# Mixture-of-experts biases of a hybrid decoder layer: b2 moved from a pass over all tokens into the expert blocks, b1 and b2 in one bias tile

## The chip, the cores and the metric

The kernel runs on 1 core of one Trainium2 chip. The metric is device time in microseconds (us), lower is better. TensorE multiplies matrices from SBUF into the 8 banks of PSUM; VectorE (DVE), ScalarE (ACT) and GpSimd (POOL) work on SBUF and PSUM; SyncE (SP) mostly issues DMAs.

## The reference, cut to what matters

One decoder layer over 512 tokens of width 1024, float32: RMSNorm and an input projection, MoBA attention beside gated linear attention, an output projection, then a top-4-of-32 mixture of experts, a gated per-layer embedding (PLE) and a final norm. The change touches the biases of the experts:

```python
def clamped_swiglu(hid):
    x_glu = jnp.minimum(hid[..., ::2], SWIGLU_LIMIT)
    x_lin = jnp.clip(hid[..., 1::2], -SWIGLU_LIMIT, SWIGLU_LIMIT)
    return x_glu * jax.nn.sigmoid(SWIGLU_ALPHA * x_glu) * (x_lin + 1.0)
...
    def expert_block(args):
        xb, e = args
        hid = xb @ w1[e] + b1[e]
        return clamped_swiglu(hid) @ w2[e] + b2[e]

    y = lax.map(expert_block, (x_rows, block_expert)).reshape(n_rows, D)
    return jnp.zeros_like(h).at[row_tok].add(y * row_gate[:, None])
```

`w1` is 32 x 1024 x 2048, `w2` 32 x 1024 x 1024, `b1` 32 x 2048 and `b2` 32 x 1024. A token's result is the sum over its four experts of gate times (hidden rows times w2, plus b2).

## The kernel before, in words

The order of every engine is written out by hand, in one program for each engine, with semaphores between them. Until about 360 us the kernel does the projections, the attentions and the output projection. A short stretch then computes the router's choice, the tables of which token goes to which row of which expert block, and the PLE projection (`ple_tile`, line 1045). From about 415 to 1565 us the experts run, and from there to 1655 us the tail: the results of the experts are gathered and added, the PLE gate is multiplied, and the final norm is stored.

An expert block has room for `CAP` = 96 rows (tokens). There is one for each of the 32 experts, and more when an expert has more than 96 tokens; in this run there are 32. POOL gathers the block's rows `XG` with an indirect DMA (line 547), TensorE transposes them (`turn_x`, line 1065), and they are split into an upper and a lower part, `XTh` and `XTl`, in the rounded type fp32r. The weights come in 12 chunks of 1 MB for each expert (`load_chunk`, issued on SP into a ring of 6 slots). ScalarE writes a chunk's upper part into `HL` (line 710) and VectorE the rest (line 1418), in a ring of 4. TensorE multiplies upper by upper, upper by rest and rest by upper: 12 matmuls of 512 columns for each chunk (`w1_chunk`, line 1077, and `w2_chunk`, line 1102). Chunks 0 to 3 and 6 to 9 are w1, and 4, 5, 10 and 11 w2. The two halves of the hidden width are staggered: while TensorE runs one half, VectorE and ScalarE clamp, take the sigmoid and multiply the other.

PSUM banks 0 and 1 hold the first half of the hidden rows, 2 and 3 the second, 4 and 5 the output of the block, which ScalarE moves out in two copies (`store_y`, line 769) and stores to `y_rows` in DRAM. `yr_out` says that the copies are done.

The bias b1 is added by TensorE (`add_b1`, line 1086): `BB` holds b1 of all experts as upper part and rest, and `sel` is a tile of ones and zeros which picks expert e. `BB` is 128 partitions by 1024: partitions 0 to 63 hold the upper part and the rest of b1 for one quarter of columns in each half, 64 to 127 the same for the other quarter. One bias matmul reads partitions 0 to 63 and the other 64 to 127. ScalarE builds `sel` for each block from a column of `pair` (`choose_bias`, line 761).

The bias b2 is not part of an expert block. For each token the sum over its experts of gate times b2 is one product: `Gd` (512 tokens by 32 experts, lines 1409 and 1410) is transposed (line 1058) and moved out to `GT` (line 739). After the last block TensorE multiplies `GT` by `b2s` in float32 (line 1149: 8 matmuls, each of which the profile counts as two passes), and VectorE adds the result to the residual `H` (line 1512). Then `add_experts` (line 1503) adds gate times each of the 16 gathered tiles of `y_rows` (16 indirect DMAs on POOL, line 562).

## Time and profile before

| | us |
|---|---|
| median of 3 runs (lowest, highest) | 1657.01 (1656.49, 1660.24) |
| the profiled execution | 1657.01 |
| its span, first to last instruction | 1655.2 |
| TensorE busy (matmuls) | 1570.3 (95%) |
| TensorE busy (weight loads) | 1063.3 (64%) |
| VectorE busy | 1267.8 (77%) |
| ScalarE busy | 985.6 (60%) |
| POOL busy | 126.9 (8%) |
| HBM read and written | 455.30 MB, 27.13 MB; 291 GB/s over the span |

Busy is the time in which an engine had an instruction at work, overlapping ones counted once. In the rows below PE is TensorE's matmul side and PEld its weight loads, which run beside the matmuls. Matmuls are pipelined and their ends are modelled, so the distance between starts tells more than the length of one. A row of the timeline merges equal instructions that follow one another: "x4" with 1.08 us is four instructions from the start of the first to the end of the last. What stands in brackets is the idle time ahead and what ended it; "issue" means nothing that the profile shows. ACTq and SPq are instructions that issue DMAs.

### The profile page before, as it was taken

How to read it: one execution, taken by the hardware profiler on the slowest of the kernel's cores; microseconds unless marked ns; L12 is line 12 of the kernel's file. 1: busy time of each engine (PE TensorE's matmuls, PEld its weight loads, DVE VectorE, ACT ScalarE, POOL GpSimd, SP SyncE). 2: the span in 40 equal slices, each digit the busy share in tenths (PEclk: the TensorE clock that was granted, in tenths of full speed). 3: DMA queues.
4: the chain of work that ended last, by engine and by line, in shares of the span. 5: the costliest groups of instructions: out<-in, count | busy, mean ns of one | idle time of the engine just before them, and what ended most of it. 6: DMA issues, size and time to landing. Idle time of an engine off the chain costs nothing.

```text
span 1655.2 us, 19957 instructions
## 1 busy us (share of the span) xinstructions
PE 1570.3 (95%) x6909; PEld 1063.3 (64%) x6909; DVE 1267.8 (77%) x1038; ACT 985.6 (60%) x881; POOL 126.9 (8%) x114
## 2 busy tenths in 40 slices
PE   5999899975999999999999999999999999999987
PEld 3887555552666666666666666666666666666533
DVE  4413233336699999999999999999999999999663
ACT  5422222222677777777777777777777777777411
POOL 4000000002020000000000000000000000000060
PEclk9999788977999999999999999999999999999989
DMA  4128300044899999999999999999999999999671
GB/s 158 52 101 291 125 13 6 8 167 137 288 388 373 373 377 385 376 368 370 372 379 376 384 368 366 366 385 379 380 372 368 371 373 386 378 375 370 233 279 51
DMA packets 132689, 482.83 MB, mean 292 GB/s; under 512 B 9235, under 2 KB 9782, under 8 KB 132662
## 3 DMA queue, kind: packets, MB, share of 16 engines
q1 hardware_dynamic: 121222, 444.04, 72.1%
q0 software_dynamic: 6112, 21.52, 4.0%
q10 hardware_dynamic: 5328, 16.91, 2.6%
q8 instruction: 17, 0.28, 0.1%
q14 instruction: 10, 0.08, 0.0%
HBM read 455.30 MB, written 27.13 MB: 291 GB/s over the span
## 4 chain that ended last, share of the span: by engine, by line
PE 92%; DVE 2%; issue 2%; ACT 1%; DMA 1%; POOL 0%; ACTq 0%; SPq 0%; POOLq 0%; DVEq 0%
PE ps L1077 43%; PE ps L1102 22%; PE ps L908 8%; PE ps L923 4%; PE ps L1171 3%; PE ps L1086 2%; PE ps L968 1%; PE ps L1065 1%; PE ps L1109 1%; PE ps L1045 1%; PE ps L990 1%; DMA XG<-f_rows,tokix 1%; PE ps L1149 1%; PE ps L942 1%; PE ps L980 1%
## 5 line engine op out<-in xcount | busy, mean ns | idle before, releaser
L1418 DVE TENSOR_TENSOR HL<-W,HL 128x2048 fp32r<-128x2048 f32 x384 | 872.8, 2287 | 68.2 <-ACT HL L710 62.3
L710 ACT ACTIVATE HL<-W 128x2048 fp32r<-128x2048 f32 x384 | 734.7, 1915 | 208.0 <-PE ps L1077 115.2
L1077 PE MATMUL ps<-HL,XTh 128*96 128x512 f32 x2048 | 562.5, 396 | 3.4 <-DVE XTl L1414 2.0
L1077 PEld LDWEIGHTS ps<-HL,XTh 128*96 128x96 f32 x2048 | 323.9, 162 | 134.5 <-DVE HL L1418 2.3
L1077 PE MATMUL ps<-HL,XTl 128*96 128x512 f32 x1024 | 320.1, 393 | 0.0
L1102 PE MATMUL ps<-HL,HIDTh 128*96 128x512 f32 x1024 | 282.3, 397 | 2.5 <-issue 2.5
L1102 PEld LDWEIGHTS ps<-HL,HIDTh 128*96 128x96 f32 x1024 | 160.2, 161 | 80.3 <-issue 17.5
L1077 PEld LDWEIGHTS ps<-HL,XTl 128*96 128x96 f32 x1024 | 164.9, 161 | 70.8
L1102 PE MATMUL ps<-HL,HIDTl 128*96 128x512 f32 x512 | 159.4, 392 | 0.0
L547 POOL DMA_INDIRECT XG<-f_rows,tokix x33 | 64.4, 1953 | 1032.2 <-PE ps L1065 1031.9
L1102 PEld LDWEIGHTS ps<-HL,HIDTl 128*96 128x96 f32 x512 | 82.2, 160 | 35.1
L1215 DVE TENSOR_TENSOR PWl<-wst,PWh 128x1024 fp32r<-128x1024 f32 x24 | 29.6, 1242 | 71.8 <-ACT PWh L597 71.1
L923 PE MATMUL ps<-wst,actT 128*128 128x512 f32 x128 | 69.7, 689 | 7.2 <-DVE H L1267 6.7
L1302 DVE SCALAR_TENSOR_TENSOR M<-dist,ps 128x128 f32<-128x128 f32 (+3 forms) x32 | 15.6, 487 | 76.7 <-PE ps L968 76.6
L743 ACT ACTIVATE HIDTh<-ps 128x384 fp32r<-128x384 f32 x64 | 31.6, 493 | 53.6 <-PE ps L1109 53.6
L658 ACT ACTIVATE M<-M,nmax 128x128 f32<-128x128 f32 (+3 forms) x32 | 17.9, 561 | 76.3 <-DVE nmax L1305 76.3
L1171 PE MATMUL ps<-wpg,actT 128*128 128x512 f32 x128 | 57.1, 605 | 0.7 <-ACT actT L828 0.7
L754 ACT ACTIVATE XTh<-ps 128x768 fp32r<-128x768 f32 x32 | 26.1, 815 | 50.1 <-PE ps L1086 38.7
L923 PEld LDWEIGHTS ps<-wst,actT 128*128 128x128 f32 x128 | 25.5, 212 | 44.1 <-issue 44.1
L601 ACT ACTIVATE W<-ps 128x512 f32<-128x512 f32 x20 | 11.9, 595 | 67.6 <-PE ps L908 67.6
L1439 DVE TENSOR_TENSOR HIDr<-T,SIG 96x512 f32<-96x512 f32 x64 | 44.1, 689 | 5.0
L1427 DVE TENSOR_SCALAR T<-ps 96x512 f32<-96x512 f32 x64 | 43.6, 681 | 1.4 <-PE ps L1086 1.4
(237 smaller groups left out, 1374.6 us busy)
## 6 DMA issues: line engine op xcount, KB each, us to landing
W<-in_w_dram SPq DMA_DIRECT2D x384, 1024.0 KB, 8.5
wst<-in_w_in_dram SPq DMA_DIRECT2D x6, 2048.0 KB, 8.0
y_rows<-actT ACTq DMA_DIRECT2D x32, 384.0 KB, 6.1
y_rows<-M SPq DMA_DIRECT2D x1, 8064.0 KB, 41.5
H<-in_x_dram SPq DMA_DIRECT2D x8, 512.0 KB, 6.4
wst<-in_w_out_dram SPq DMA_DIRECT2D x2, 2048.0 KB, 16.7
wpg<-in_w_ple_gate_dram SPq DMA_DIRECT2D x2, 2048.0 KB, 9.6
f_rows<-M ACTq DMA_DIRECT2D x4, 512.0 KB, 2.9
```

Source lines behind the costliest of these rows:

```text
L547: pool.indirect_dma_start(XG[:], None, f_rows, bass.IndirectOffsetOnAxis(ap=tokix[:, b:b + 1].bitcast(U32), axis=0)).then_inc(xg_in, 16)
L710: act.activation(HL[:, k % HRING, 0], w_slot(k), ACT.Copy).then_inc(w_hi, 1)
L743: act.activation(HIDTh[:, 4 * h:4 * h + 4], ps[:, 2 * h, 0:4 * CAP].rearrange("p (f j) -> p f j", f=4), ACT.Copy).then_inc(hth_out, 1)
L908: last = pe.matmul(ps[:, g % 4], l, r, start=(c == 0 and m == 0), stop=(c == NC - 1 and m == 2))
L923: last = pe.matmul(ps[:, 3], actT[:, c, t * P:(t + 1) * P], wst[:, n, c], start=(c == 0), stop=(c == NC - 1))
L1077: last = pe.matmul(ps[0:CAP, 2 * h + n], xt[:, c], HL[:, s, part, cc * 1024 + n * 512:cc * 1024 + (n + 1) * 512], start=(c == 0 and xt is ...
L1086: last = pe.matmul(ps[0:CAP, 2 * h + n], sel[rows, :], BB[rows, h * 512:(h + 1) * 512], start=False, stop=True)
L1102: last = pe.matmul(ps[0:CAP, 4 + n], ht[:, f], HL[:, s, part, ff * 1024 + n * 512:ff * 1024 + (n + 1) * 512], start=(f == 0 and ht is HIDT ...
L1171: last = pe.matmul(ps[:, 2 + 2 * (t % 2) + n], actT[:, c, t * P:(t + 1) * P], wpg[:, n, c], start=(c == 0), stop=(c == NC - 1))
L1418: dve.tensor_tensor(HL[:, k % HRING, 1], w_slot(k), HL[:, k % HRING, 0].bitcast(F32), ALU.subtract).then_inc(w_lo, 1)
L1427: dve.tensor_scalar(t1, ps[0:CAP, 2 * h:2 * h + 2, 0:512:2], LIMIT, None, ALU.min).then_inc(glu_min, 1)
L1439: dve.tensor_tensor(HIDr[:, h * 512:(h + 1) * 512], T2[:], SIG[:], ALU.mult).then_inc(hid_ready, 1)
```

## The change

`b1` and `b2` are put side by side in one tile: `BB` is now 64 partitions by 3072 columns. Partitions 0 to 31 hold the upper part, 32 to 63 the rest; columns 0 to 2047 are b1, 2048 to 3071 are b2. `sel` and `pair` shrink to 64 partitions. The b1 matmuls read all 64 partitions of `sel` and another part of the columns of `BB` each. A new function `add_b2` starts the accumulation of banks 4 and 5 with b2 of the block's expert, ahead of the w2 matmuls, so that each row of `y_rows` has its bias when the gate multiplies it. `Gd`, `GT`, `b2s`, the float32 b2 matmuls and VectorE's adds go.

```diff
-        b1raw = actT[:].rearrange("p c n -> p (c n)")[:, 0:D]
+        b12raw = actT[:].rearrange("p c n -> p (c n)")[0:2 * NE, 0:3 * D]
...
-            b1_v = b1[0].rearrange("e (h q n) -> e h q n", h=2, q=2)
-            for r in range(4):
-                act.dma_start(b1raw[r * NE:(r + 1) * NE, :].rearrange("e (h n) -> e h n", h=2), b1_v[:, :, r // 2, :]).then_inc(bias_in, 16)
-            act.dma_start(b2s[:], b2[0]).then_inc(b2_in, 16)
+            for i in range(2):
+                act.dma_start(b12raw[i * NE:(i + 1) * NE, 0:2 * D], b1[0]).then_inc(bias_in, 16)
+                act.dma_start(b12raw[i * NE:(i + 1) * NE, 2 * D:3 * D], b2[0]).then_inc(bias_in, 16)
...
-            act.activation(BB[:], b1raw, ACT.Copy).then_inc(bb_hi, 1)
-            act.wait_ge(gt_done, 1)
-            act.activation(GT[:], ps[0:NE, 4], ACT.Copy).then_inc(gt_out, 1)
+            act.activation(BB[:], b12raw, ACT.Copy).then_inc(bb_hi, 1)
...
-                    act.wait_ge(h1_done, b * 2)
-                act.activation(sel[:], pair[:, bass.ds(e, 1)].to_broadcast([P, CAP]), ACT.Copy).then_inc(sel_ready, 1)
+                    act.wait_ge(sel_used, b)
+                act.activation(sel[:], pair[:, bass.ds(e, 1)].to_broadcast([2 * NE, CAP]), ACT.Copy).then_inc(sel_ready, 1)
...
                 for n in range(2):
-                    rows = slice(n * 2 * NE, (n + 1) * 2 * NE)
-                    last = pe.matmul(ps[0:CAP, 2 * h + n], sel[rows, :], BB[rows, h * 512:(h + 1) * 512], start=False, stop=True)
+                    q = 2 * h + n
+                    last = pe.matmul(ps[0:CAP, q], sel[:], BB[:, q * 512:(q + 1) * 512], start=False, stop=True)
                 last.then_inc(h1_done, 1)
+
+            def add_b2(b, first=False):
+                if not first:
+                    pe.wait_ge(yr_out, b * 2)
+                for n in range(2):
+                    last = pe.matmul(ps[0:CAP, 4 + n], sel[:], BB[:, 2 * D + n * 512:2 * D + (n + 1) * 512], start=True, stop=False)
+                last.then_inc(sel_used, 1)
...
                 add_b1(b, 1)
+                add_b2(b, first)
                 w2_chunk(b, 0, 0, 10, chunks(b, 10))
...
-            dve.tensor_reduce(pair[:], ident[:].rearrange("p (j e) -> p e j", e=NE), AX.X, ALU.add).then_inc(pair_ready, 1)
+            dve.tensor_tensor(pair[:], ident[0:2 * NE, 0:NE], ident[0:2 * NE, NE:2 * NE], ALU.add).then_inc(pair_ready, 1)
...
-            link(dve.tensor_tensor(prod, oh, gate[:].rearrange("p t k -> p (t k)").unsqueeze(2).to_broadcast([P, A, NE]), ALU.mult))
-            dve.tensor_reduce(Gd[:], prod.rearrange("p (t k) e -> p t e k", k=TOPK), AX.X, ALU.add).then_inc(gd_ready, 1)
...
-            for r in (1, 3):
-                rows = slice(r * NE, (r + 1) * NE)
-                dve.tensor_tensor(BB[rows, :], b1raw[rows, :], BB[rows, :].bitcast(F32), ALU.subtract).then_inc(bb_ready, 1)
+            dve.tensor_tensor(BB[NE:2 * NE, :], b12raw[NE:2 * NE, :], BB[NE:2 * NE, :].bitcast(F32), ALU.subtract).then_inc(bb_ready, 1)
...
-            for t in range(NT):
-                dve.wait_ge(b2_done, t + 1)
-                dve.tensor_tensor(H[:, t], H[:, t], ps[:, B2_BANK[t]:B2_BANK[t] + 2].rearrange("p a n -> p (a n)"), ALU.add).then_inc(b2_added, 1)
-            dve.wait_ge(b2_added, NT)
```

TensorE in the body of the expert loop, from the last w1 matmuls of a block to its first w2 matmuls, before (line numbers are those of each kernel; `ps` is PSUM, and each row names the moving and the stationary tile):

```order
L1077 MATMUL ps<-HL,XTl 96x512 x2
L1077 MATMUL ps<-HL,XTh 96x512 x4
L1077 MATMUL ps<-HL,XTl 96x512 x2
L1086 MATMUL ps<-BB,sel 96x512 x2
L1091 REGISTER_ALU
L1102 MATMUL ps<-HL,HIDTh 96x512 [waits yr_out,htl_out,w_lo]
L1102 MATMUL ps<-HL,HIDTh 96x512 x3
L1102 MATMUL ps<-HL,HIDTl 96x512 x2
```

And of the change:

```order
L1063 MATMUL ps<-HL,XTl 96x512 x2
L1063 MATMUL ps<-HL,XTh 96x512 x4
L1063 MATMUL ps<-HL,XTl 96x512 x2
L1072 MATMUL ps<-BB,sel 96x512 x2
L1079 MATMUL ps<-BB,sel 96x512 [waits yr_out]
L1079 MATMUL ps<-BB,sel 96x512
L1084 REGISTER_ALU
L1091 MATMUL ps<-HL,HIDTh 96x512 [waits htl_out,w_lo]
L1091 MATMUL ps<-HL,HIDTh 96x512 x3
L1091 MATMUL ps<-HL,HIDTl 96x512 x2
```

The b1 pair stands where it stood; the b2 pair is new behind it, and the wait for `yr_out` has moved from the first w2 matmul to the first b2 matmul.

VectorE at the end of the tables and the start of the weight splits, before (`M` and `Gd` are the gates by token and expert, `HL` the split weights):

```order
L1408 CAST tokix<-ps 96x54 [waits tok_done,dve_step]
L1409 TENSOR_TENSOR M<-M,gate 128x512
L1410 TENSOR_REDUCE Gd<-M 128x128 [waits dve_step]
L1418 TENSOR_TENSOR HL<-W,HL 128x2048 [waits w_hi] x4
L1473 TENSOR_TENSOR BB<-actT,BB 32x1024 [waits bb_hi]
L1473 TENSOR_TENSOR BB<-actT,BB 32x1024
L1414 TENSOR_TENSOR XTl<-ps,XTh 128x768 [waits xh_ready]
```

And of the change:

```order
L1390 CAST tokix<-ps 96x54 [waits tok_done,dve_step]
L1398 TENSOR_TENSOR HL<-W,HL 128x2048 [waits w_hi] x4
L1451 TENSOR_TENSOR BB<-actT,BB 32x3072 [waits bb_hi]
L1394 TENSOR_TENSOR XTl<-ps,XTh 128x768 [waits xh_ready]
L1398 TENSOR_TENSOR HL<-W,HL 128x2048 [waits w_hi]
```

The two instructions on `Gd` are gone, and the two on `BB` have become one that is three times as long.

## Rows read from the trace of the kernel before

**Rows 1.** The page's chain that ended last, shares of the span by line
```profile
PE ps L1077 43%; PE ps L1102 22%; PE ps L908 8%; PE ps L923 4%; PE ps L1171 3%; PE ps L1086 2%; PE ps L968 1%; PE ps L1065 1%; PE ps L1109 1%; PE ps L1045 1%; PE ps L990 1%; DMA XG<-f_rows,tokix 1%; PE ps L1149 1%; PE ps L942 1%; PE ps L980 1%
```

**Rows 2.** Windows: stretch, busy us and count of each engine, PEclk, DMA share, GB/s
```profile
600.00:800.00 200.00, 200.00 (x922) 138.12 (x921) 188.56 (x129) 148.93 (x112) 10.45 (x6) 1.00 1.00 374
```

**Rows 3.** Waits, 450 to 1550 us: engine, line, releaser: us, times, longest
```profile
ACT HL L710 <- PE ps L1077: 101.7, 123, 1.5
...
SPq L377 <- DVE HL L1418: 864.5, 367, 13.0
```

**Rows 4.** Timeline of TensorE: start, us, engine, line, operation, count
```profile
837.34 1.16 PE L1102 MATMUL ps<-HL,HIDTh 128*96 128x512 f32 x4
...
853.65 1.08 PE L1077 MATMUL ps<-HL,XTh 128*96 128x512 f32 x4
854.57 0.62 PE L1077 MATMUL ps<-HL,XTl 128*96 128x512 f32 x2
855.12 0.47 PE L1086 MATMUL ps<-BB,sel 64*96 64x512 f32 x2
855.52 1.16 PE L1102 MATMUL ps<-HL,HIDTh 128*96 128x512 f32 x4
856.52 0.62 PE L1102 MATMUL ps<-HL,HIDTl 128*96 128x512 f32 x2
...
873.02 1.16 PE L1102 MATMUL ps<-HL,HIDTh 128*96 128x512 f32 x4
```

**Rows 5.** Groups by line: TensorE's b1 matmuls, and their weight loads
```profile
L1086 PE MATMUL ps<-BB,sel 64*96 64x512 f32 x128 | 30.1, 467 | 0.0
...
L1086 PEld LDWEIGHTS ps<-BB,sel 64*96 64x96 f32 x128 | 10.2, 156 | 24.8 <-issue 24.8
```

**Rows 6.** Timeline of TensorE's weight loads (PEld), tail of the expert loop
```profile
1565.34 0.29 PEld L1149 LDWEIGHTS ps<-b2s,GT 32*128 32x128 f32 x2 [0.39 <-issue]
1565.88 0.18 PEld L1149 LDWEIGHTS ps<-b2s,GT 32*128 32x128 f32 x1 [0.24 <-issue]
1566.31 0.18 PEld L1149 LDWEIGHTS ps<-b2s,GT 32*128 32x128 f32 x1 [0.24 <-issue]
```

**Rows 7.** Timeline of ScalarE, one expert block
```profile
863.16 1.06 ACT L769 ACTIVATE actT<-ps 96x512 f32<-96x512 f32 x2
```

**Rows 8.** ScalarE's DMA issues (ACTq), and the chain's gather of block 0
```profile
370.62 2.63 ACTq L723 DMA_DIRECT2D actT<-in_b_dram  x4
...
400.46 12.02 DMA XG<-f_rows,tokix
```

**Rows 9.** Timeline of VectorE ahead of the expert loop
```profile
391.40 0.68 DVE L1409 TENSOR_TENSOR M<-M,gate 128x512 f32<-128x512 f32 x1
...
393.08 8.89 DVE L1418 TENSOR_TENSOR HL<-W,HL 128x2048 fp32r<-128x2048 f32 x4
```

**Rows 10.** Timeline of POOL ahead of the expert loop
```profile
397.69 2.47 POOL L540 TENSOR_TENSOR rstd<-ss,mhalf 128x1 f32<-128x1 f32 x1
400.46 2.50 POOL L547 DMA_INDIRECT XG<-f_rows,tokix  x1 [0.29 <-POOL rstd L540]
414.40 0.93 POOL L547 DMA_INDIRECT XG<-f_rows,tokix  x1 [11.44 <-PE ps L1065]
```

**Rows 11.** Windows, as in rows 2, ahead of the loop and in the tail
```profile
397.00:421.00 24.00, 6.40 (x20) 4.52 (x21) 8.36 (x6) 3.51 (x5) 6.52 (x4) 0.51 0.78 257
1568.00:1588.00 20.00, 12.63 (x22) 5.54 (x21) 13.65 (x12) 1.40 (x3) 12.75 (x13) 0.51 0.83 303
```

**Rows 12.** The chain in the tail; POOL's fourth gather and its landing (DMA issues)
```profile
1565.41 11.14 PE ps L1149 x16
...
1581.79 1.30 DVE H L1503
...
1575.08 0.94 POOL L562 DMA_INDIRECT W<-y_rows,sloti  x1 [0.30 <-issue]
...
W<-y_rows,sloti POOLq DMA_INDIRECT x1, 5.9
```

More of the change, by code:

```diff
@@ L112, in hybrid_layer @@
         brow = sb("brow", [1, NE])
-        pair = sb("pair", [P, NE])
-        Gd = sb("Gd", [P, NT, NE])
+        pair = sb("pair", [2 * NE, NE])
         ss = sb("ss", [P, 8])
@@ L316, in hybrid_layer @@
         htl_out = sem("htl_out")
+        sel_used = sem("sel_used")
         gffn_in = sem("gffn_in")
@@ L1093, in w2_chunk @@
                     pe.wait_ge(htl_out, b * 2 + (h + 1))
-                    if h == 0 and first_block(b):
-                        pe.wait_ge(gt_out, 1)
-                    elif h == 0:
-                        pe.wait_ge(yr_out, b * 2)
                 for ff in range(2):
@@ L1102, in w2_chunk @@
                             last = pe.matmul(ps[0:CAP, 4 + n], ht[:, f], HL[:, s, part, ff * 1024 + n * 512:ff * 1024 + (n + 1) * 512],
-                                             start=(f == 0 and ht is HIDTh and part == 0), stop=(f == NC - 1 and ht is HIDTl))
+                                             start=False, stop=(f == NC - 1 and ht is HIDTl))
                 last.then_inc(piece_used, 1)
@@ L1134, in _ @@
             turn_x(0)
[L1135 removed]
+            pe.wait_ge(bb_ready, 1)
             expert_block(0, True)
@@ L1142, in _ @@
                 w2_chunk(n + (NE - 1), 1, j, 4 + j, (n + NE) * NK + (j - 1))
-            pe.wait_ge(b2_in, 16)
-            for t in range(NT):
-                if t == NT - 1:
-                    pe.wait_ge(b2_added, 1)
-                for i in range(2):
-                    last = pe.matmul(ps[:, B2_BANK[t] + i], GT[:, t * P:(t + 1) * P], b2s[:, i * 512:(i + 1) * 512], start=True, stop=True)
-                last.then_inc(b2_done, 1)
             pe.wait_ge(wst_in[0], 128)
```

18 lines of the change are left out of this document (3 added, 15 removed).

## The prediction

> **What bounds the kernel now.** I read the page's chain of waits first. Two lines, both TensorE matmuls over expert weights, hold 65% of it [rows 1]. Next come the windows: between 600 and 800 us TensorE is busy 200.00 of 200 us at full clock, VectorE 188.56, ScalarE 148.93, and the DMA engines stand at a share of 1.00 [rows 2]. Two things look full, so the waits must decide. Between 450 and 1550 us the list of waits has no row for TensorE's matmuls; ScalarE waits for TensorE ahead of its weight copies (101.7 us on one line) and never for a DMA, and the queue on SP waits 864.5 us for VectorE [rows 3]. The transfers wait for ring slots, and the slots wait for TensorE. So TensorE sets the period of an expert block, and what is added to it there counts 32 times. The matmuls that follow the second b1 pair start at 837.34 in one block and at 873.02 in the next: the period is 35.68 us [rows 4].
>
> **The matmuls that change.** The b1 bias is added by a pair of matmuls that contract 64 rows. In before the first reads partitions 0 to 63 and the second 64 to 127, and they write different PSUM banks. They run side by side: the x2 lasts 0.47 us in the timeline, and one alone lasts 467 ns [rows 4, 5]. Matmuls of 128 rows start 0.23 us apart: from 853.65 four of them take 0.92 us.
>
> What a b1 pair costs now, by the starts in rows 4: from the XTl pair at 854.57 to the b1 pair 0.55 us, where the ordinary distance behind two matmuls is 0.46; from the b1 pair to the next line 0.40; and that line's first four take 1.00 instead of 0.92. That is 0.09 + 0.40 + 0.08 = 0.57 us, of which 0.23 is one stream of 512 columns and the rest is entering and leaving the 64-row form.
>
> In the changed kernel all bias matmuls read partitions 0 to 63 of `sel` and `BB`. The b1 pair can no longer run side by side, and behind the second pair stand two more for b2, on the same partitions. The form is entered and left as often as before, twice a block. What grows is the number of streams in a row: 1 becomes 2 behind the first half, and 1 becomes 4 behind the second. That is 1 + 3 = 4 further streams a block.
>
> The price of one further stream: no row of before shows 64-row matmuls of 512 columns behind one another on the same partitions. Nearest by columns and type are the 128-row ones, 0.23 each [rows 4]. Nearest by form are the b2 matmuls of the tail, 32 rows, always on partitions 0 to 31: the passage from the first pass to the second takes 0.54 us (1565.34 to 1565.88), the following ones 0.43, and each load of 0.18 starts with the pass ahead of it, so it is hidden [rows 6]. A short contraction, once it runs, shows no gap between passes. I take 0.231, the distance of the 128-row ones. The bounds: 0 for the b1 streams, if one pair costs the same in both layouts; and 0.231 + 0.156 = 0.387 for every further stream, if each had to load its 156 ns of weights in the open [rows 5]. Both are rivals below.
>
> Sum in the expert loop: 4 x 0.231 = 0.92 us a block, and 32 x 0.924 = 29.6 us.
>
> Waits in the loop. `add_b2` waits for `yr_out` ahead of its matmuls, where the first w2 matmul did before; the whole w2 half is queued behind it, and ScalarE and VectorE wait for that half's ring slots. ScalarE's two copies start at 863.16 and last 1.06 us together [rows 7], and TensorE comes to the place ahead of 873.02: more than 8 us to spare, so it costs nothing. `sel` is rewritten after `sel_used`, which rises ahead of a w2 chunk that ScalarE has by then waited for anyway; nothing. The b1 results come 0.23 us later twice a block, and VectorE's clamp waits for them; TensorE never waits for what follows from the clamp [rows 3], and if it did, 0.46 us a block would be the most. I take 0. ScalarE and VectorE do no more per block than before, and a period of 36.6 us gives them and the transfers slack.
>
> **Prologue.** Ahead of the first block the chain runs through ScalarE's issues, matmuls of the PLE projection, ScalarE, POOL, and a gather of 12.02 us [rows 8]. Four b1 loads of 2.63 us together and one of b2 become four in all: some 0.6 us off the chain, if the wider ones issue as fast. The two VectorE instructions for `Gd` go, 393.08 - 391.40 = 1.7 us, so the weight splits begin and end about 2.3 us earlier [rows 9]. That matters, because POOL's small power takes 2.47 us and the gather's own issue 2.50 us while the splits run, and the next such issue, beside an idle VectorE, takes 0.93 [rows 10]. At best 2 + 1.6 us more come back; at worst the gather meets the first weight loads and gives nothing. Against it `BB` grows from 1024 to 3072 columns: ScalarE's copy takes at most 3.2 us (512 columns take 0.53 in rows 7) and VectorE's rest 3.3 (2048 take 8.89 / 4 in rows 9). Both start behind the last PLE tile: 400.2 + 1.1 + 3.2 + 3.3 = 407.8, and the gather lands at 412.5. So it is hidden, by 4.7 us; without that cover it would cost its 4 us over the present pair. TensorE works at half clock there [rows 11], and part of a gain is lost if the return of the clock does not move along. Bounds: 5 us gained, 1 us lost. I take 2.0 gained.
>
> **Tail.** The b2 passes (11.14 us) and VectorE's four adds go. They stand on the chain, yet little comes back, because the gathers of expert rows are late next. VectorE starts its fourth add of a gathered row at 1581.79. The fourth gather is issued at 1575.08 and lands 5.9 us later, at 1580.98 [rows 12]. So 0.8 us. TensorE idles longer ahead of the tail; its clock is already at half in the 20 us from 1568 on [rows 11]. If it came back a few us later or earlier behind the resumed matmuls, 1 to 2 us would be lost or won. I take 0.8 gained; bounds 3 gained, 2 lost.
>
> **Sum.** The profiled execution took 1657.01 us (span 1655.2, and 1.8 around it), which is also the median. 1657.0 + 29.6 - 2.0 - 0.8 = 1683.8 us. A measurement of this kernel tells about 0.3%, 5 us, from no change.
>
> **Rivals.**
> Only b2 counts. If the 0.40 us between the b1 pair and the next line already hold two streams, a pair costs the same in both layouts and only the two b2 streams are new: 32 x 2 x 0.231 = 14.8, and 1657.0 + 14.8 - 2.8 = 1669.0. For it: 0.57 us is more than two plain matmuls (0.46). Against it: both are recorded as starting together, and entering a short form costs the 32-row passes 0.54 - 0.43 = 0.11 us behind the first pass alone, so two streams with 0.09, 0.11 and 0.08 around them would make 0.74 and not 0.57. Chance 0.09.
>
> Weights in the open. If a load can't run under the matmul ahead when both use the same partitions, a further stream costs 0.387: 128 x 0.387 = 49.5, and 1657.0 + 49.5 - 2.8 = 1703.7. Against it: the 32-row passes keep 0.43 us with their loads starting as the pass ahead starts [rows 6]. Chance 0.06.
> The Trainium skill (TensorE: Matmul & The Clock Gate, "The mechanism") says that a weight load overlaps a running matmul only where the row groups differ, which would be this rival. The trace disagrees for the 32-row passes; for 64 rows no row of before decides.
>
> Not slower: the transfers set the period. The DMA share is 1.00 [rows 2], so the new 0.92 us of TensorE would fill a hole that weight loads leave anyway, and the time would be 1657.0 - 2.8 = 1654.2. Its place is the wait ahead of a weight copy, and it decides once TensorE idles 0.92 us a block for a landing. Against it: TensorE has no such idle time and ScalarE no wait on a DMA [rows 3]. Chance 0.03; it lies within 0.3%.
>
> Prologue or tail beyond their bounds, with the loop as forecast: 0.02.
>
> **How the numbers follow.** Forecast 0.80, with its own range 1678 to 1689: the bounds of prologue and tail will hardly all fall on one side, and a price of 0.22 to 0.24 makes 1.3 us either way. The first rival lies at 1669; the range reaches down to 1668 to take it in, and on the high side stops at 1691, short of 1703.7, which leaves out little over 0.1. Faster by over 0.3% would need a free period and the prologue's best gain together: 0.02. Within 0.3%: 0.03. Slower: 0.95.
>
> **What would show it.** A b1 pair should last some 0.7 us as x2 and not 0.47, and the four bias matmuls ahead of the second half's w2 should take 1.1 us from the first start to the next line. The period should be 36.6 us; 36.1 speaks for the first rival, 37.2 for the second, 35.7 for the third. The gather of block 0 should be issued 1 to 3 us earlier, and VectorE's fourth add of an expert row should start on a landing. A TensorE wait on `yr_out` in the loop, or one on VectorE, would be a step I have missed.

## The result, and the profile after

The changed kernel takes 1682.2 us, the median of four runs (1681.07 to 1687.1), against 1657.07 of the kernel before beside it (four runs, 1656.49 to 1660.24): a ratio of 1.0155, with a 95% interval of 1.0140 to 1.0171. That is 25.1 us slower. The forecast was 1683.8. The profiled execution took 1683.0 us, its span is 1681.2.

The loop, by the page of the changed kernel and its windows (columns as in rows 2):

```profile
PE ps L1063 42%; PE ps L1091 22%; PE ps L898 8%; PE ps L913 4%; PE ps L1153 3%; PE ps L1072 2%; PE ps L958 1%; PE ps L1051 1%; PE ps L1098 1%; PE ps L1079 1%; PE ps L980 1%; PE ps L1035 1%; PE ps L970 1%; PE ps L932 1%; PE ps L852 1%
...
600.00:800.00 200.00, 200.00 (x910) 137.18 (x908) 184.34 (x125) 145.57 (x110) 10.43 (x6) 1.00 1.00 364
```

TensorE still fills the stretch, but does 910 instructions in it where it did 922, and the transfers run at 364 GB/s instead of 374. The list of waits between 450 and 1570 us still has no row for its matmuls (engine, line, releaser: us, times, longest):

```profile
ACT HL L703 <- PE ps L1063: 101.3, 122, 1.5
ACT HL L703 <- PE ps L1091: 89.8, 122, 1.1
```

ScalarE waits for TensorE, as in rows 3. So nothing but TensorE's own work sets the period. The bias matmuls in its timeline, to be read beside rows 4 (start, us, engine, line, operation, count):

```profile
839.95 0.62 PE L1063 MATMUL ps<-HL,XTl 128*96 128x512 f32 x2
840.51 0.69 PE L1072 MATMUL ps<-BB,sel 64*96 64x512 f32 x2
841.04 0.62 PE L1079 MATMUL ps<-BB,sel 64*96 64x512 f32 x2
841.59 1.16 PE L1091 MATMUL ps<-HL,HIDTh 128*96 128x512 f32 x4
842.59 0.62 PE L1091 MATMUL ps<-HL,HIDTl 128*96 128x512 f32 x2
```

The b1 pair as x2 now lasts 0.69 us and not 0.47; the four bias matmuls take 1.08 us from their first start (840.51) to the next line (841.59). Around them stand the same small prices as before: 0.56 us ahead (839.95 to 840.51), where 0.46 is ordinary, and the first four of L1091 take 1.00 us to the next line, where 0.92 is ordinary. The period, from the transposes of `HIDr` in block 1 to those in block 31 over 30, rose from 35.687 to 36.607 us: 0.920 for four further streams, 0.230 each.

The groups of weight loads say the same of what stands in the open:

```profile
L1072 PEld LDWEIGHTS ps<-BB,sel 64*96 64x96 f32 x128 | 15.4, 158 | 24.8 <-issue 24.8
L1079 PEld LDWEIGHTS ps<-BB,sel 64*96 64x96 f32 x64 | 10.1, 157 | 4.5
```

Had each of the four further streams had its load of 157 ns in the open, the period would have grown by 4 x 0.387 = 1.55 us and not by 0.920; so the loads run under the stream ahead. The Trainium skill (TensorE: Matmul & The Clock Gate, "The mechanism") says in one sentence that a load overlaps only where the row groups differ, and in another that a load into the background weight buffer is pulled ahead too. All four matmuls use partitions 0 to 63, so the trace disagrees with the first sentence and fits the second.

**Where the time went.** The span splits at four points that both traces have: the issue of block 0's gather, the first w1 matmul, the transposes of `HIDr` behind the loop, and the end of the last w2 matmul.

| stretch, us | before | after | difference |
|---|---|---|---|
| start to the issue of the gather | 400.46 | 401.12 | +0.7 |
| issue to first w1 matmul | 15.66 | 9.13 | -6.5 |
| first w1 to the transposes behind the loop | 1140.6 | 1169.1 | +28.5 |
| transposes to the end of the last w2 | 8.7 | 12.0 | +3.3 |
| last w2 to the end | 89.8 | 89.8 | 0.0 |
| span | 1655.2 | 1681.2 | +26.0 |

The third row is 0.9 us less than 32 x 0.920. TensorE's half clock lasts to 414.17 us, 3.9 us beyond the first w1 matmul at 410.25, where before it lasted to 421.36, 5.2 beyond 416.12; 1.3 us less at half clock is worth some 0.65 of the 0.9 (an estimate).

**The start.** POOL ahead of the loop, after; to be read beside rows 10:

```profile
395.83 4.37 POOL L532 TENSOR_SCALAR ss<-ss 128x1 f32<-128x1 f32 x1 [4.98 <-ACT wst L724]
400.28 0.54 POOL L533 TENSOR_TENSOR rstd<-ss,mhalf 128x1 f32<-128x1 f32 x1
401.12 1.12 POOL L540 DMA_INDIRECT XG<-f_rows,tokix  x1 [0.29 <-POOL rstd L533]
```

And what the chain of waits has for the gather and the next steps (start, us, what):

```profile
401.12 5.50 DMA XG<-f_rows,tokix
...
406.76 1.53 PE ps L1051 x8
408.28 0.02 issue
408.31 0.82 ACT XTh L744
...
409.15 0.97 DVE XTl L1394
```

The gather is not issued earlier, as forecast, but 0.7 us later; its transfer takes 5.50 us instead of 12.02. (From one execution to the next the whole start shifts by some us: the issue lies between 397.29 and 409.53 in the fourteen traces. Counted from the start of POOL's instruction ahead of it, it stands at 5.29 us after, 401.12 - 395.83, and at 4.49 before, 400.46 - 395.97, so it is later by 0.8 there too.) Its first packet comes 1.8 us behind the start of the issue, before 7.0. The queue on SP hints at the reason, after and then before:

```profile
402.00 0.32 SPq L422 DMA_DIRECT2D ple_rows<-wst  x1
402.37 5.48 SPq L370 DMA_DIRECT2D W<-in_w_dram  x6
...
401.70 4.73 SPq L377 DMA_DIRECT2D W<-in_w_dram  x6
```

Now POOL's issue ends at 402.24 and the weight loads of block 0 begin at 402.37. Before, the issue ended at 402.96 and the loads began at 401.70. The order of the two has flipped, though in both kernels the loads begin 1.24 to 1.25 us behind the start of the gather's issue: what changed is the length of that issue, 1.12 us instead of 2.50. Experiments 4 to 8 ask whether the order is the cause.

**Behind the loop.** TensorE, after:

```profile
1579.35 0.41 PE L1098 MATMUL ps<-ident,HIDr 96*128 96x96 f32 x3
1582.55 0.24 PE L1098 MATMUL ps<-ident,HIDr 96*128 96x96 f32 x1 [2.79 <-issue]
1584.06 1.23 PE L1091 MATMUL ps<-HL,HIDTh 128*96 128x512 f32 x4 [1.26 <-DVE HIDTl L1423]
1585.09 1.05 PE L1091 MATMUL ps<-HL,HIDTl 128*96 128x512 f32 x2
1585.94 1.91 PE L1091 MATMUL ps<-HL,HIDTh 128*96 128x512 f32 x4
```

It stands still for 2.79 us between the third and the fourth of four equal transposes, with nothing in the profile that it could wait for. At 1580.02 the trace has 16 KB on the queue of kind "instruction" (q8). Then four matmuls take 1.91 us instead of 1.08: the granted clock is 0.5 from 1584.94 to 1588.36. Before, the four transposes stood together and the next line began 3.03 us behind their start:

```profile
1556.69 0.49 PE L1109 MATMUL ps<-ident,HIDr 96*128 96x96 f32 x4
1559.72 1.08 PE L1102 MATMUL ps<-HL,HIDTh 128*96 128x512 f32 x4 [2.54 <-issue]
```

Also there 16 KB of instructions come 0.65 us behind the start of the transposes. The instructions' fetch was in both kernels; what it falls between differs. Of the 3.3 us in the table, 1.7 are ahead of the first w2 matmul (4.71 us from the first transpose to it, before 3.03) and 1.6 are the half clock behind it (the last 24 w2 matmuls take 7.3 us, before 5.7). The fall of the clock doesn't need the longer standstill: experiments 7, 8, 10 and 12 have the one of the kernel before and the fall too.

**The tail.** VectorE's first three adds of gathered rows start on landings:

```profile
1601.35 1.29 DVE L1481 SCALAR_TENSOR_TENSOR H<-W,gate,H 128x1024 f32<-128x1024 f32 x1 [13.90 <-DMA W<-y_rows,sloti]
1603.56 1.28 DVE L1481 SCALAR_TENSOR_TENSOR H<-W,gate,H 128x1024 f32<-128x1024 f32 x1 [0.93 <-DMA W<-y_rows,sloti]
1605.53 3.80 DVE L1481 SCALAR_TENSOR_TENSOR H<-W,gate,H 128x1024 f32<-128x1024 f32 x3 [0.68 <-DMA W<-y_rows,sloti]
```

The fourth, which was forecast to start on a landing of its own, follows the third without idle time; it is the third gather's landing that sets it. The transposes of `H` begin 16.9 us behind the last w2 matmul (1608.28), before 17.8 (1583.22): 0.9 gained. The 16 PLE gate matmuls behind them take 9.48 us and before 8.54, since the half clock now lasts to 4.7 us behind their start (1615.66 against 1610.91) and before to 2.9: 0.9 lost.

### The profile page after: what moved, and what is told of

Same layout as the page of the kernel before. It is cut to its first block, busy times and chain, and to the rows that moved or that the text cites. A ratio compares the mean times of both kernels' runs of the same rounds, so it can differ in the third digit from the quotient of the medians.

```text
span 1681.2 us, 20035 instructions
## 1 busy us (share of the span) xinstructions
PE 1589.6 (95%) x6953; PEld 1073.8 (64%) x6953; DVE 1266.6 (75%) x1031; ACT 990.0 (59%) x880; POOL 125.3 (7%) x114
## 4 chain that ended last, share of the span: by engine, by line
PE 92%; DVE 2%; issue 2%; ACT 2%; DMA 1%; POOL 1%; SPq 0%; ACTq 0%; POOLq 0%; DVEq 0%
PE ps L1063 42%; PE ps L1091 22%; PE ps L898 8%; PE ps L913 4%; PE ps L1153 3%; PE ps L1072 2%; PE ps L958 1%; PE ps L1051 1%; PE ps L1098 1%; PE ps L1079 1%; PE ps L980 1%; PE ps L1035 1%; PE ps L970 1%; PE ps L932 1%; PE ps L852 1%
## 5 line engine op out<-in xcount | busy, mean ns | idle before, releaser
L1091 PE MATMUL ps<-HL,HIDTh 128*96 128x512 f32 x1024 | 283.5, 398 | 1.3 <-DVE HIDTl L1423 1.3
L1091 PEld LDWEIGHTS ps<-HL,HIDTh 128*96 128x96 f32 x1024 | 160.7, 162 | 91.9 <-issue 28.7
L1091 PE MATMUL ps<-HL,HIDTl 128*96 128x512 f32 x512 | 160.4, 394 | 0.0
L540 POOL DMA_INDIRECT XG<-f_rows,tokix x33 | 58.3, 1767 | 1058.5 <-PE ps L1051 1058.2
L1091 PEld LDWEIGHTS ps<-HL,HIDTl 128*96 128x96 f32 x512 | 82.6, 161 | 35.4
L1153 PEld LDWEIGHTS ps<-wpg,actT 128*128 128x128 f32 x128 | 24.9, 198 | 31.2 <-issue 30.1
```

The source lines that it names most:

```text
L540: pool.indirect_dma_start(XG[:], None, f_rows, bass.IndirectOffsetOnAxis(ap=tokix[:, b:b + 1].bitcast(U32), axis=0)).then_inc(xg_in, 16)
L1091: last = pe.matmul(ps[0:CAP, 4 + n], ht[:, f], HL[:, s, part, ff * 1024 + n * 512:ff * 1024 + (n + 1) * 512], start=False, stop=(f == NC - ...
L1153: last = pe.matmul(ps[:, 2 + 2 * (t % 2) + n], actT[:, c, t * P:(t + 1) * P], wpg[:, n, c], start=(c == 0), stop=(c == NC - 1))
```

## The experiments

All were timed in three rounds (the last in five) against the kernel before on the same chip. Ratios are to that kernel. Batches differ by up to 1.3 us in its median (1657.79 to 1659.11), so the ratios are compared, not the times.

**1 and 2. Is it the layout, or the number of matmuls?** The first puts the bias pairs of the changed kernel on the two partition halves, as b1 stood before, for b1 and for b2. `BB` is 128 partitions by 1536 for it, and the b2 loads are issued on SP:

```diff
-                    q = 2 * h + n
-                    last = pe.matmul(ps[0:CAP, q], sel[:], BB[:, q * 512:(q + 1) * 512], start=False, stop=True)
+                    rows = slice(n * 2 * NE, (n + 1) * 2 * NE)
+                    last = pe.matmul(ps[0:CAP, 2 * h + n], sel[rows, :], BB[rows, h * 512:(h + 1) * 512], start=False, stop=True)
...
-                    last = pe.matmul(ps[0:CAP, 4 + n], sel[:], BB[:, 2 * D + n * 512:2 * D + (n + 1) * 512], start=True, stop=False)
+                    rows = slice(n * 2 * NE, (n + 1) * 2 * NE)
+                    last = pe.matmul(ps[0:CAP, 4 + n], sel[rows, :], BB[rows, D:D + 512], start=True, stop=False)
```

> The changed kernel, with b1 and b2 laid out so that the two matmuls of every bias pair read different halves of the partitions (0 to 63 and 64 to 127), as the b1 pair did before the change. Theory (what the change costs in the loop is streams of 512 columns that stand behind one another, 0.231 us each; two on different partitions run side by side): per block 4 further streams become 1, the period falls from 36.61 to about 35.9 us, and the time from 1682.2 to about 1660 us. Rival (the cost is the two b2 matmuls and their wait for the output copies, the layout is worth nothing): the period stays at 36.6 and the time at 1682.

Measured: 1660.69 us, ratio 1.0007 (0.9990 to 1.0024), period 35.936 us. TensorE's timeline of this kernel:

```profile
864.73 0.62 PE L1066 MATMUL ps<-HL,XTl 128*96 128x512 f32 x2
865.28 0.48 PE L1075 MATMUL ps<-BB,sel 64*96 64x512 f32 x2
865.59 0.39 PE L1083 MATMUL ps<-BB,sel 64*96 64x512 f32 x2
865.91 1.16 PE L1095 MATMUL ps<-HL,HIDTh 128*96 128x512 f32 x4
```

Both pairs run side by side, and b2 costs 0.25 us a block here, 8.0 us over 32 blocks, where the change costs 0.92 a block. What costs is that the four streams stand one behind another.

The second is the first with matmuls of all 128 rows (b1 is shown, b2 is alike): `sel` has two copies, one with ones for the upper and one for the lower half of the partitions, and each matmul reads all of `BB`'s rows, of which the zeros drop the other half:

```diff
-                    last = pe.matmul(ps[0:CAP, 2 * h + n], sel[rows, :], BB[rows, h * 512:(h + 1) * 512], start=False, stop=True)
+                    last = pe.matmul(ps[0:CAP, 2 * h + n], sel[:, n], BB[:, h * 512:(h + 1) * 512], start=False, stop=True)
```

> As e1_two_groups, but every bias matmul contracts all 128 partitions: sel has one copy of 96 columns for each half with zeros in the other 64 partitions, so no matmul changes the form of the array and none runs side by side. Theory (0.231 us a matmul, and entering and leaving the 64-row form costs some 0.34 us a visit on top of its streams): six plain matmuls a block, 1.39 us, against 0.57 + 0.80 = 1.37 in e1: the same period of 35.9 us and a time within 2 us of e1. Rival (the change of form costs nothing, what is seen around it is only the recording): e1 would be faster by 3 streams, 0.69 us a block, 22 us.

Measured: 1663.3 us, ratio 1.0025 (1.0009 to 1.0040), period 35.954. The median is 2.6 us above experiment 1, where 2 were allowed; from the issue of the gather to the end the profiled executions are within 0.7 us of each other (1260.1 against 1259.4), so most of it lies ahead of all that is changed. The timeline shows why the period is the same:

```profile
870.72 0.62 PE L1066 MATMUL ps<-HL,XTl 128*96 128x512 f32 x2
871.18 0.63 PE L1075 MATMUL ps<-BB,sel 128*96 128x512 f32 x2
871.64 0.63 PE L1083 MATMUL ps<-BB,sel 128*96 128x512 f32 x2
872.11 1.08 PE L1095 MATMUL ps<-HL,HIDTh 128*96 128x512 f32 x4
```

Full height costs 0.46 us for a lone pair and 0.92 for two. Side by side, a lone pair costs 0.57 (rows 4: 0.09 ahead, 0.40, and 0.08 behind), and two together 0.80 (0.09, 0.31, 0.32 and 0.08 in experiment 1). A block has one of each: 1.37 against 1.38. Side by side pays only where several pairs stand together.

**3. One part alone: the new layout without b2.** The changed kernel without `add_b2`; the output then lacks b2.

```diff
-                add_b2(b, first)
```

> The changed kernel without add_b2: the two b2 matmuls of each block are left out, so the output lacks b2; everything else, the shared bias tile too, stays. Theory: 32 x 0.462 = 14.8 us less than the changed kernel, 1667.4 us, period 36.15. Rival (the b1 pair costs the same in both layouts and the whole cost of the loop is b2): the period would fall back to 35.69 and the time to 1652.

Measured: 1664.93 us, ratio 1.0034 (1.0017 to 1.0052), period 36.153. Against 35.687 of before, the b1 pairs alone cost 0.466 us a block, two streams of 0.233; b2 adds 0.454. Half of the loop's loss comes from b1's new layout, as the working had it, and the rival by which b1 costs nothing is out. The time is 2.5 us below the 1667.4 that was forecast, and behind the loop there is no gap here (8.2 us instead of 12.0):

```profile
1565.14 0.50 PE L1100 MATMUL ps<-ident,HIDr 96*128 96x96 f32 x4
1566.90 1.15 PE L1093 MATMUL ps<-HL,HIDTh 128*96 128x512 f32 x4 [1.26 <-DVE HIDTl L1424]
```

At the start, the small power on POOL stretches over the whole of VectorE's splits: 9.13 us for what takes 0.55 by itself.

```profile
388.76 9.13 POOL L533 TENSOR_TENSOR rstd<-ss,mhalf 128x1 f32<-128x1 f32 x1
400.20 0.19 POOL L532 TENSOR_SCALAR ss<-ss 128x1 f32<-128x1 f32 x1 [2.31 <-ACT wst L724]
400.48 0.55 POOL L533 TENSOR_TENSOR rstd<-ss,mhalf 128x1 f32<-128x1 f32 x1
401.31 1.12 POOL L540 DMA_INDIRECT XG<-f_rows,tokix  x1 [0.29 <-POOL rstd L533]
```

**4. The kernel before without b2.** No `Gd`, `GT`, `b2s`, no matmuls and adds of b2; the output lacks b2. It has the period of before and shows what the removed parts were worth.

```diff
-            link(dve.tensor_tensor(prod, oh, gate[:].rearrange("p t k -> p (t k)").unsqueeze(2).to_broadcast([P, A, NE]), ALU.mult))
-            dve.tensor_reduce(Gd[:], prod.rearrange("p (t k) e -> p t e k", k=TOPK), AX.X, ALU.add).then_inc(gd_ready, 1)
...
-                    last = pe.matmul(ps[:, B2_BANK[t] + i], GT[:, t * P:(t + 1) * P], b2s[:, i * 512:(i + 1) * 512], start=True, stop=True)
```

> The kernel before without anything of b2: no gates by token and expert, no transposes of them, no b2 load, no b2 matmuls and adds in the tail; the output lacks b2. The loop is untouched, period 35.69. Theory (what came back in the changed kernel ahead of the loop, 5.9 us, comes from VectorE being idle while POOL makes the first gather's descriptors, because the weight splits end earlier and the longer copy of the biases holds back VectorE's last instruction there): here that copy is short, so VectorE works in that time again, and only 0 to 2 us are gained there; time 1654 to 1657. Rival (the gain comes from the two VectorE instructions and the one issue less, whatever VectorE does later): 5 to 7 us gained, time 1650 to 1652.

Measured: 1653.12 us, ratio 0.9950 (0.9930 to 0.9970), period 35.687. My theory of that time, by which this kernel's short instructions on `BB` would keep the gather late, fell: the transfer takes 5.49 us here too, and the first w1 matmul is 9.1 us behind the issue, as in the changed kernel. So the gain ahead of the loop does not hang on what VectorE does behind its splits. It can come from the missing `Gd` instructions or from the missing load of b2; experiment 5 separates these. Nothing is won in the tail, which takes 91.9 us instead of 89.8, and the time lies between the two ranges that were named.

**5. `Gd` put back.** The changed kernel with the two VectorE instructions at their old place, their result unused.

```diff
+            link(dve.tensor_tensor(prod, oh, gate[:].rearrange("p t k -> p (t k)").unsqueeze(2).to_broadcast([P, A, NE]), ALU.mult))
+            link(dve.tensor_reduce(Mk[:], prod.rearrange("p (t k) e -> p t e k", k=TOPK), AX.X, ALU.add))
```

> The changed kernel with the two VectorE instructions on the gates by token and expert put back ahead of the weight splits (their result is not used). Loop and tail unchanged, period 36.61. Theory A (in all four kernels without them POOL's small instruction ran out exactly when VectorE's burst of four splits ended, and the gather followed it; so the burst's end sets the gather): the burst ends 1.75 us later, the first expert matmul comes 1.5 to 2 us later, time 1684 against 1682.2. Theory B (with them POOL's instructions fall between splits, the gather is issued inside the burst and its packets start only when VectorE has no more work in that place, as in the kernel before, where issue to first packet took 7.0 us instead of 1.8): first expert matmul up to 6 us later, 1686 to 1688. Rival C (the gain ahead of the loop came from the one issue less on ScalarE's queue): no change, 1682.

Measured: 1687.87 us, ratio 1.0188 (1.0164 to 1.0213); the first w1 matmul at 415.44. Two instructions of 1.7 us bring back 6.3 us between issue and first w1. POOL of this kernel:

```profile
395.43 1.76 POOL L532 TENSOR_SCALAR ss<-ss 128x1 f32<-128x1 f32 x1 [4.98 <-ACT wst L724]
397.28 2.47 POOL L533 TENSOR_TENSOR rstd<-ss,mhalf 128x1 f32<-128x1 f32 x1
400.04 2.50 POOL L540 DMA_INDIRECT XG<-f_rows,tokix  x1 [0.29 <-POOL rstd L533]
```

These are the lengths of before (rows 10), although ScalarE's issues are those of the changed kernel. So ScalarE's fewer loads have no part in it. The time is that of theory B; the reason B gives, packets that wait for VectorE, is what experiment 6 asks about.

**6. Is it what VectorE does while the gather waits?** The kernel before, where VectorE's rest of `BB` waits for the gather.

```diff
+            dve.wait_ge(xg_in, 16)
```

> The kernel before, with VectorE's two instructions for the rest of b1 held back until the first gather has landed. Nothing is left out. Theory B (descriptors of the gather are made on POOL and wait while VectorE works): the packets start at about 404 us instead of 407.5, the gather lands about 3 us earlier, VectorE's 2.5 us then stand ahead of its next step and give part of it back; the time is 0 to 3 us less than before. Rival (the late packets come from the weight loads that were queued first, not from VectorE): the packets start at 407.5 as before, and the held-back work costs 2.5 us, time 2.5 us more than before.

Measured: 1661.82 us, ratio 1.0013 (0.9985 to 1.0041). The transfer takes 11.51 us, and its first packet comes at 408.06, although VectorE is idle from 403.01 on. The theory that VectorE's instructions behind the splits delay the packets fell.

**7. Is it the weight loads?** The kernel before, where SP holds chunks 6 to 11 of block 0 until the gather has landed.

```diff
+            sp.wait_ge(xg_in, 16)
             for k in range(6, 10):
                 sp.wait_ge(w_lo, k - 5)
```

> The kernel before, with the weight loads of chunks 6 to 11 held back on SP until the first gather has landed. Theory L (the gather's packets are late because the weight loads were issued 1.3 us ahead of the end of its own issue and fill the DMA queues; in the changed kernel the order is the other way round by 0.1 us): first packet 2 to 3 us after the issue instead of 7.0, first expert matmul at 410 to 412 instead of 416.1, and 3 to 5 us less, 1652 to 1654, if the loads, now 5 us later, are still in time for block 0. Rival V (a gather that is issued beside VectorE's burst is slow by itself): first packet 6 to 7 us after the issue as before, and no gain.

Measured: 1653.21 us, ratio 0.9966 (0.9949 to 0.9984). The gather has its old issue of 2.50 us and nearly its new speed:

```profile
400.42 5.95 DMA XG<-f_rows,tokix
...
406.39 3.70 SPq L377 DMA_DIRECT2D W<-in_w_dram  x6
```

The loads begin at 406.39. The transfer of the gather falls from 12.02 to 5.95 us without any change on VectorE or POOL. Its first packet comes 0.8 us behind the end of the issue, where before it came 4.5 behind it. The weight loads are the cause, and a long issue beside a busy VectorE is not slow by itself.

**8. The same order without a wait.** The kernel before, with the two `Gd` instructions behind the first rest of `XTl`, and their transposes and copy moved along:

```diff
             rest_x(0)
+            link(dve.tensor_tensor(prod, oh, gate[:].rearrange("p t k -> p (t k)").unsqueeze(2).to_broadcast([P, A, NE]), ALU.mult))
+            dve.tensor_reduce(Gd[:], prod.rearrange("p (t k) e -> p t e k", k=TOPK), AX.X, ALU.add).then_inc(gd_ready, 1)
             second_half(0)
```

> The kernel before, with the two VectorE instructions on the gates by token and expert moved from ahead of the weight splits to behind the lower part of the first block's rows, and the transposes and the copy that follow from them moved along. Nothing is left out. Theory (e5 and the changed kernel differ by these two ahead of the splits alone, and by 5.2 us at the first expert matmul): POOL's instruction runs out when the burst ends, the gather is issued after it, the first expert matmul comes at 410.5 to 411 instead of 416.1, and the time falls by 4 to 6 us. Rival (work moved to the start of block 0 stands on the chain there): half of the gain or none.

Measured: 1652.86 us, ratio 0.9965 (0.9948 to 0.9982); the first w1 matmul at 409.35. Seven traces in one table: when POOL's issue of the gather ends, when SP begins with the weight loads, and how long the chain counts the gather's transfer.

| kernel | issue ends | loads begin | transfer |
|---|---|---|---|
| before | 402.96 | 401.70 | 12.02 |
| 5, `Gd` put back | 402.54 | 401.29 | 11.76 |
| 6, rest held | 404.01 | 402.75 | 11.51 |
| after | 402.24 | 402.37 | 5.50 |
| 4, no b2 | 402.71 | 402.83 | 5.49 |
| 7, loads held | 402.92 | 406.39 | 5.95 |
| 8, `Gd` late | 401.27 | 401.39 | 5.58 |

The transfer is short wherever the issue ends ahead of the loads, without an exception; the other seven traces agree (experiment 10: loads at 401.07, issue ends at 402.32, transfer 11.49; experiments 1, 2, 3, 9, 11 and 12: loads 0.12 to 0.13 us behind the end of the issue, transfer 5.53 to 5.82). `Gd` moves the order so: without it VectorE's splits start 1.8 us earlier and end at 400.14, and POOL's first small instruction is stretched to their end (4.37 us). Both the gather's issue and, by way of the last PLE tile and its store on SP, the loads wait for POOL's next instruction, so these two move together: save for experiment 7, the loads begin 1.24 to 1.25 us behind the start of the issue in every trace. But the issue now stands beside an idle VectorE and takes 1.12 us instead of 2.50, and that alone brings its end ahead of the start of the loads, by 0.12 to 0.13 us. No run has a short issue behind the loads.

**9. Does TensorE's idle time in the tail cost the gain there?** The changed kernel with 60 further matmuls of 512 columns on a free bank behind the last w2 matmul.

```diff
+            for i in range(60):
+                pe.matmul(ps[0:CAP, 7], HIDTh[:, 0], XTh[:].rearrange("p c j -> p (c j)")[:, 0:512], start=True, stop=True)
```

> The changed kernel with 60 matmuls of no use (stationary 96, moving 512 columns, into a free bank) behind the last expert block, where TensorE waits 17 us for the first gathered rows. Theory (the four 0.9 us that the missing b2 adds save on the way to the first transposes are lost because TensorE's clock is at half for longer in the first PLE gate matmuls): these take 6.9 us instead of 9.5 and the time falls by 2 to 3 us, to 1679.5. Rival (the clock drops there whatever TensorE does, as it did in the kernel before while its b2 matmuls ran): no change or, if the 60 last longer than the wait, up to 3 us more.

Measured: 1685.09 us, ratio 1.0179 (1.0157 to 1.0202). The windows of this kernel (columns as in rows 2):

```profile
1593.60:1607.00 13.40, 13.40 (x60) 9.41 (x59) 2.36 (x2) 1.28 (x3) 5.96 (x6) 1.00 0.76 263
...
1611.00:1617.60 6.60, 5.91 (x9) 2.50 (x8) 3.77 (x4) 0.95 (x2) 5.30 (x5) 0.50 1.02 403
```

My theory fell. The clock stays at 1.00 while TensorE idles (it has work again at 1610.11), then falls to a half at 1610.89, just ahead of the gate matmuls (1612.00), for 6.8 us; the first 16 take 9.95 us and not 9.48. From the last w2 matmul to the end the profiled execution takes 89.1 us, in the changed kernel 89.8, and the intervals of the two ratios overlap: neither a gain of 2 to 3 us nor a loss is shown. A clock that is held up earlier doesn't help where its fall lands on the work.

**10. The pairs of before at full height.** The kernel before with experiment 2's form for b1 alone.

```diff
-                    last = pe.matmul(ps[0:CAP, 2 * h + n], sel[rows, :], BB[rows, h * 512:(h + 1) * 512], start=False, stop=True)
+                    last = pe.matmul(ps[0:CAP, 2 * h + n], sel[:, n], BB[:, h * 512:(h + 1) * 512], start=False, stop=True)
```

> The kernel before, with sel as two copies of 96 columns, zero in the other 64 partitions, so that each b1 matmul contracts all 128 partitions of BB. Nothing is left out. Theory (in e1 and e2 a side-by-side pair and its change of form cost 0.56 us where two plain matmuls cost 0.46): the period falls from 35.69 to about 35.5 us, and the time by 6 us. Rival (a side-by-side pair is never worse than two in a row): the period stays or grows.

Measured: 1651.66 us, ratio 0.9971 (0.9959 to 0.9984), period 35.493: 0.194 us less a block. It confirms the price in rows 4: a lone pair side by side costs 0.57, two plain streams 0.46, and in this kernel it stands twice a block.

**11. Can the gap behind the loop be moved?** The changed kernel with 200 further waits in the body for further blocks, which isn't entered in this run.

```diff
-            n = extra_blocks(pe, lambda i: expert_block(i + NE))
+            def extra_body(i):
+                for _ in range(200):
+                    pe.wait_ge(consts, 1)
+                expert_block(i + NE)
+            n = extra_blocks(pe, extra_body)
```

> The changed kernel with 200 waits that are already met in a part of TensorE's program that is skipped in this run (the body for experts with more than 96 tokens), so that the code behind the loop stands 200 instructions further on. Nothing is left out or executed in addition. Theory (behind the loop TensorE stands still for 2.7 to 3.9 us between its third and fourth transpose because 16 KB of its code are fetched just then, in all kernels with add_b2; in those without it the boundary falls elsewhere and nothing stands still): no such gap, the last w2 matmul comes 3 to 4 us earlier behind the loop's end, the clock does not drop in between, and the time falls from 1682.2 to 1678.5. Rival (the gap is the work of something in add_b2, such as a late semaphore): the gap stays and the time too.

Measured: 1684.68 us, ratio 1.0156 (1.0114 to 1.0198). The forecast, no gap and 3 to 4 us less, failed. TensorE's timeline of this kernel:

```profile
1583.69 0.62 PE L1091 MATMUL ps<-HL,HIDTl 128*96 128x512 f32 x2
1587.44 0.55 PE L1098 MATMUL ps<-ident,HIDr 96*128 96x96 f32 x4 [3.12 <-issue]
1589.25 1.05 PE L1091 MATMUL ps<-HL,HIDTh 128*96 128x512 f32 x2 [1.26 <-DVE HIDTl L1427]
```

The four transposes are whole again, but the gap is ahead of them, 3.12 us, and the stretch from the first w1 to the last w2 is as long as in the changed kernel (1181.2 against 1181.1 us). Instructions that never run move the gap, so it belongs to where the code lies and not to what it does. Together with the 16 KB on the instruction queue at 1584.73 this points to a fetch that the skipped body makes necessary. That the fetch is what TensorE waits for is inferred from the times, not shown by itself. Experiments 3 and 4 have 16 KB on that queue as well, 0.8 and 0.6 us behind the start of these transposes, and no such gap: the fetch alone doesn't make one.

**12. Both findings in the kernel before.** Experiments 8 and 10 together.

```diff
-                    last = pe.matmul(ps[0:CAP, 2 * h + n], sel[rows, :], BB[rows, h * 512:(h + 1) * 512], start=False, stop=True)
+                    last = pe.matmul(ps[0:CAP, 2 * h + n], sel[:, n], BB[:, h * 512:(h + 1) * 512], start=False, stop=True)
...
             rest_x(0)
+            link(dve.tensor_tensor(prod, oh, gate[:].rearrange("p t k -> p (t k)").unsqueeze(2).to_broadcast([P, A, NE]), ALU.mult))
```

> This is the kernel before with two changes together: each b1 pair contracts all 128 rows, with two copies of sel (full-height form, 0.19 us less per block when it was run alone), and the two VectorE instructions for Gd stand behind the first rest of XTl (the gather of block 0 then goes ahead of the weight loads, first w1 matmul 5 to 7 us earlier when it was run alone). Theory that the two add: period 35.49 us, first w1 matmul at 409 to 411 us, 1657.5 - 6.1 - 5.5 = 1646 us (1643 to 1649). Rival: the gains of the start are not additive, because full height alone already began its w1 matmuls 1.2 us earlier and what stands behind the loop or the return of the clock gives the start's gain back: period 35.49, but 1651 to 1653 us, no better than either alone.

Measured, in five rounds: 1645.99 us (1645.19 to 1655.17), ratio 0.9922 (0.9905 to 0.9939), period 35.493. The two add: the ratios of experiments 8 and 10 multiply to 0.9936, inside this interval. This version beats both kernels. The profiled execution is the one of 1655.17 us, the slowest of the seven: its gather is issued at 409.53, as TensorE's granted clock between 200 and 300 us was 0.74 and 0.81 and not 0.83 and 0.86, ahead of all that is changed. From that issue to the end it takes 1243.9 us, before 1254.7: 10.8 less. The single ones took 1249.9 and 1250.1, 4.8 and 4.6 less, which makes 9.4.

## Why the prediction was right, and where it wasn't

**The bound: right.** TensorE sets the period. No wait of its matmuls appeared, and neither `yr_out` nor the clamp held it. The rival "not slower", by which the transfers set the period, is out, as they fell to 364 GB/s.

**The loop, 29.6 us: right in its mechanism and price.** Forecast 4 x 0.231 = 0.924 us a block, measured 0.920. Experiment 3 splits it into 0.466 for b1 and 0.454 for b2; experiment 1 undoes it but for 0.249. The first two rivals, with periods of 36.1 and 37.2, are out. The two prices that no row of before had, whether a 64-row stream behind another of the same partitions is a full stream and whether its load hides, were taken from the nearest rows on both sides: 0.231 of the 128-row ones, and the hidden loads of rows 6. Both held. The signs named ahead came: 0.69 for 0.7, 1.08 for 1.1, period 36.607 for 36.6. The stretch itself grew by 28.5 and not by 29.6, for the greater part since the clock came back 1.3 us sooner after the first matmul.

**The start, -2.0 us: mis-sized, and by a mechanism that I had wrong.** Measured -5.9 (first w1 416.12 to 410.25), and with the clock's return some -7: beyond the bound of 5 that the prediction allowed. The failing step is that the weight splits end earlier, POOL's instructions and the issue shorten, and so the gather is issued 1 to 3 us earlier. The splits ended 1.8 us earlier and the issue shortened to 1.12 us, but POOL's first instruction grew to 4.37, and the gather was issued 0.7 us later. I had taken the transfer of 12.02 us in rows 8 as the gather's own length, though a gather of 128 rows takes 5.9 in rows 12 and this one has 96 rows; that difference was the thing to ask about. I had also seen that the gather could meet the first weight loads, and priced it only as a loss of the gain. It was the other way: before it met them, after it didn't. Cover for the larger `BB` was as reckoned to 0.2 us (its rest ends at 408.00, forecast 407.8), but the gather lands at 406.62 and not 412.5, so `BB` now ends behind the landing, and only 1.1 us ahead of the rest of `XTl` at 409.15.

**Behind the loop, no term at all: missed, +3.3 us.** The working took all between the last block's transposes and the b2 passes as unchanged. The trace of before had a sign: 2.54 us of idle "issue" on TensorE in front of the first w2 matmul behind the loop, which I hadn't read. Before, some 1.26 us of it cost nothing, as the w2 matmuls would have waited for VectorE that long anyway (experiment 3); in the changed kernel the gap stands ahead of that wait and counts in full. That made 1.7 us of the 3.3, and a half clock of 3.4 us the other 1.6.

**The tail, -0.8 us: measured 0.0.** The gain itself came (0.9), but on the landing of the third gather and not of the fourth, and the clock took it back (0.9), inside the bounds given.

**The sum.** Forecast 29.6 - 2.0 + 0.0 - 0.8 = +26.8; in the span 28.5 - 5.9 + 3.3 + 0.0 = +26.0 with rounding. The two misses are 3.9 us of gain and 3.3 of loss and nearly cancel, so the closeness of 1683.8 to 1682.2 is in part luck: the loop's term held, the others did not.

## What to carry to other kernels

A matmul that picks a bias row costs a stream of its columns whatever its height; two on different partition halves share one stream's time, but a lone pair pays 0.34 us more for entering and leaving that form, where a second plain stream costs 0.23. Before a DMA's time is taken as its own, compare it with a like one elsewhere in the trace and see whether large loads were issued ahead of it: a small gather on the critical path belongs ahead of the megabytes that aren't. And read the places where the program leaves a loop: idle "issue" there is real time that moves with the length of the code.

## What the runs showed that I had not expected

- A gather whose issue ends 0.1 us ahead of the weight loads has its first packet 1.8 us after the start of the issue; one whose issue ends 1.3 us behind their start has it after 6.5 to 7.0. Holding the loads alone turns 12.02 us into 5.95 (experiment 7).
- A small POOL instruction that starts while VectorE splits weights can last until VectorE's series ends: 4.37 us (0.19 alone) in the changed kernel, 9.13 us (0.55 alone) in experiment 3.
- TensorE stands still for 2.5 to 3.6 us within some us of leaving the loop (2.54 before, 2.79 after, 3.59 in experiment 5), and where exactly depends on code that isn't run (experiment 11); experiments 3 and 4, which leave instructions out, show no such gap there.
- TensorE's granted clock fell to a half at 1610.89 us, behind 60 dense matmuls from 1593.52 to 1607.49 and idle time to 1610.11 (experiment 9); and it fell for 3.4 us close behind the loop in the changed kernel and in experiments 7 to 12, for 6.8 us in experiments 1, 2 and 5, but not in the kernel before nor in experiments 3, 4 and 6. What picks these moments stays open.
